# Attention of twelve pairs: value products two pairs back, and all turns in one F32 block between the two gate chunks

### Which function is being tuned?

```python
HEAD_DIM = 64; META = 16; WINDOW = 128        # 256 tokens and 16 meta tokens, width 1024

def window_sink_attention(q, k, v, sink):     # branch A: 8 query heads, 2 key heads
    ...
    s = jnp.concatenate([s_meta, s_win], axis=-1)
    m = jnp.maximum(jnp.max(s, axis=-1, keepdims=True), sk)
    p = jnp.exp(s - m)
    p = (p / (jnp.sum(p, axis=-1, keepdims=True) + jnp.exp(sk - m))).astype(v.dtype)
    o = (jnp.einsum('bnhgqm,bmhd->bnqhgd', p[..., :META], vm)
         + jnp.einsum('bnhgqk,bnkhd->bnqhgd', p[..., META:], vb))

def neighbourhood_attention(q, k, v, rpb):    # branch B: 8 heads, keys near the query on a 4 x 64 grid
    ...
    s_win = jnp.einsum('brcqhd,brckhd->bhrcqk', qg, kg).astype(jnp.float32) * scale + bias[None]
    p = jax.nn.softmax(jnp.concatenate([s_meta, s_win], axis=-1), axis=-1).astype(v.dtype)
```

### What was edited?

The scores of pair s, then a gate chunk, then one block (value products of pair s-2, both turns of pair s-1, the units of the meta tokens), then the second gate chunk. The second turn goes through bank 4 and the meta copies through bank 5, which held scores of pair s; the meta units go through bank 3. So the block waits for the logits of pair s, and the scores of the next pair wait for the copies out of banks 4 and 5. VectorE and ScalarE take their copies in the matching order.

```diff
@@ PE
                 def scores_pair(p):
...
-                    if p > 0:
-                        pe.wait_ge(logits_ready, l * 48 + 4 * p)
+                    if p >= 2:
+                        pe.wait_ge(probsT_dve, l * (2 * PAIRS) + 2 * p - 2)
@@ turn1
-                    pe.wait_ge(probsT_act, l * (2 * PAIRS) + 2 * p + 1)
...
-                            pe.transpose(PS[:, 6, kt * SEQ + qt * P:kt * SEQ + (qt + 1) * P],
+                            pe.transpose(PS[:, 4, kt * SEQ + qt * P:kt * SEQ + (qt + 1) * P],
...
-                    if p > 0:
-                        pe.wait_ge(o_lo_done, l * PAIRS + p)
...
-                        mm = pe.transpose(PS[0:PARTS, 7, qt * P:(qt + 1) * P], p_meta[:, p % 2, qt, :], ident)
+                        mm = pe.transpose(PS[0:PARTS, 5, qt * P:(qt + 1) * P], p_meta[:, p % 2, qt, :], ident)
@@ pv
                     pe.wait_ge(probsT_dve, l * (2 * PAIRS) + 2 * p + 2)
+                    if p > 0:
+                        pe.wait_ge(o_lo_done, l * PAIRS + p)
@@ the steps of PE
-                for s in range(PAIRS):
...
-                    scores_pair(s)
-                    if s == 0:
-                        gate(0)
-                        gate(1)
-                    else:
...
-                        turn0(s - 1)
-                        gate(2 * s)
-                        turn1(s - 1)
-                        gate(2 * s + 1)
...
-                        pv(s - 1)
+                def full_precision_part(s):
+                    if s < PAIRS:
+                        pe.wait_ge(logits_ready, l * 48 + 4 * s + 4)
+                    if s >= 2:
+                        pv(s - 2)
+                    if s > 0:
                         turn0(s - 1)
+                        turn1(s - 1)
                     if s in units:
                         m_scores(units[s])
                     if s - 1 in units:
+                        pe.wait_ge(m_probs_ready, l * 3 + units[s - 1] + 1)
                         m_turn(units[s - 1])
                     if s - 2 in units:
                         m_pv(units[s - 2])
+                for s in range(PAIRS):
...
+                    scores_pair(s)
+                    gate(2 * s)
+                    full_precision_part(s)
+                    gate(2 * s + 1)
+                full_precision_part(PAIRS)
...
-                turn0(PAIRS - 1)
-                pe.wait_ge(logits_ready, l * 48 + 48)
                 for u, (m, n) in enumerate(BRANCH_ORDER):
                     s = u // 2
                     if u == 2:
-                        turn1(PAIRS - 1)
-                    if u == 3:
                         pv(PAIRS - 1)
@@ VectorE
+                def second_half(s):
+                    if s > 0:
+                        turned1(s - 1)
+                        meta_probs_rest(s - 1)
                     if s >= 2:
                         pair_lo(dve, l, s - 2)
+                    if s in units:
+                        m_logits(units[s])
+                    if s - 2 in units:
+                        m_lo(dve, l, units[s - 2])
+                for s in range(PAIRS):
+                    if s - 1 in units:
+                        m_rden(units[s - 1])
+                    for b in range(2):
+                        logits_pair(s, b)
                     if s > 0:
                         part_lo(2 * s - 1)
...
                     rden_pair(s)
                     gate_out(2 * s)
...
                     if s < PAIRS - 1:
                         score_lo(s + 1)
+                    second_half(s)
                     part_lo(2 * s)
                     gate_out(2 * s + 1)
+                part_lo(2 * PAIRS - 1)
+                second_half(PAIRS)
@@ ScalarE
+                def second_half(s):
                     if s >= 2:
                         pair_hi(act, l, s - 2)
                     if s > 0:
                         turned0(s - 1)
+                        meta_probs(s - 1)
+                    if s - 1 in units:
+                        m_turned(units[s - 1])
+                    if s - 2 in units:
+                        m_hi(act, l, units[s - 2])
...
                     if s < PAIRS - 1:
                         score_hi(s + 1)
-                    if s - 1 in units:
-                        m_exp(units[s - 1])
-                    if s > 0:
-                        meta_probs(s - 1)
+                    second_half(s)
                     for j in (2 * s, 2 * s + 1):
                         split_hi(cb + (c + j + AHEAD), (sl + c + j + AHEAD) % RING)
+                    if s in units:
+                        m_exp(units[s])
+                second_half(PAIRS)
```

More of the change, by code:

```diff
@@ L503, in m_out @@
         def m_out(a, m):
-            return a[:, 4 * m:4 * m + 4, SEQ:L], PS[:, 6, 0:64].rearrange("p (t i) -> p t i", t=4)
+            return a[:, 4 * m:4 * m + 4, SEQ:L], PS[:, 3, 0:64].rearrange("p (t i) -> p t i", t=4)
         def m_hi(act, l, m):
@@ L1093, in meta_probs @@
                     act.wait_ge(turned1_out, l * PAIRS + p + 1)
-                    act.activation(pt_meta[0:PARTS, :], PS[0:PARTS, 7, 0:SEQ], ACT.Copy).then_inc(probsT_act, 1)
+                    act.activation(pt_meta[0:PARTS, :], PS[0:PARTS, 5, 0:SEQ], ACT.Copy).then_inc(probsT_act, 1)
                 def m_exp(m):
@@ L1111, in m_turned @@
                     if m == 1:
-                        act.activation(PTm[PARTS:PARTS + META, 0:192], PS[0:META, 6, 0:192], ACT.Copy).then_inc(m_probsT, 2)
+                        act.activation(PTm[PARTS:PARTS + META, 0:192], PS[0:META, 3, 0:192], ACT.Copy).then_inc(m_probsT, 2)
                         return
-                    act.activation(PTm, PS[:, 6, 0:256], ACT.Copy).then_inc(m_probsT, 1)
-                    act.activation(PTm2[PARTS:PARTS + META, :], PS[0:META, 6, 256:384], ACT.Copy).then_inc(m_probsT, 1)
+                    act.activation(PTm, PS[:, 3, 0:256], ACT.Copy).then_inc(m_probsT, 1)
+                    act.activation(PTm2[PARTS:PARTS + META, :], PS[0:META, 3, 256:384], ACT.Copy).then_inc(m_probsT, 1)
                 def load_bias(p):
@@ L1143, in _ @@
                         turned0(s - 1)
-                    if s == PAIRS:
-                        break
+                        meta_probs(s - 1)
[4 more added lines that the diff above has]
+                for s in range(PAIRS):
+                    if s == 7 and units:
+                        meta_queries(2)
                     for b in range(2):
@@ L1177, in _ @@
                     if s == 1:
-                        meta_probs(PAIRS - 1)
                         pair_hi(act, l, PAIRS - 1)
@@ L1884, in m_scores @@
                         if m != 1:
-                            mm = pe.matmul(PS[r:r + 64, 6, 0:L], q_meta[r:r + 64, m // 2, :],
+                            mm = pe.matmul(PS[r:r + 64, 3, 0:L], q_meta[r:r + 64, m // 2, :],
                                            qk[r:r + 64, (R_KA, None, R_KC)[m], :], start=True, stop=True)
@@ L1888, in m_scores @@
                         for t in range(4):
-                            mm = pe.matmul(PS[32 * b:32 * b + META, 6, META * t:META * t + META], qk[r:r + 64, R_QB + t, SEQ:L],
+                            mm = pe.matmul(PS[32 * b:32 * b + META, 3, META * t:META * t + META], qk[r:r + 64, R_QB + t, SEQ:L],
                                            qk[r:r + 64, R_KB + t, P:KEY_TURN], start=True, stop=True)
@@ L1896, in m_turn @@
                         for t in range(4):
-                            mm = pe.transpose(PS[0:META, 6, 48 * t:48 * t + 48], Sm[0:48, META * t:META * t + META],
+                            mm = pe.transpose(PS[0:META, 3, 48 * t:48 * t + 48], Sm[0:48, META * t:META * t + META],
                                               ident[0:48, 0:48])
@@ L1900, in m_turn @@
                         for kt in range(2):
-                            pe.transpose(PS[:, 6, kt * P:(kt + 1) * P], Sm[:, kt * P:(kt + 1) * P], ident)
-                        mm = pe.transpose(PS[0:META, 6, 256:384], Sm[:, SEQ:L], ident)
+                            pe.transpose(PS[:, 3, kt * P:(kt + 1) * P], Sm[:, kt * P:(kt + 1) * P], ident)
+                        mm = pe.transpose(PS[0:META, 3, 256:384], Sm[:, SEQ:L], ident)
                     mm.then_inc(m_turned_out, 1)
@@ L1911, in m_pv @@
                                 vc = v_column(1, t, b)
-                                mm = pe.matmul(PS[64 * b:64 * b + 64, 6, META * t:META * t + META], v_tok[PARTS:PARTS + META, 2, vc:vc + 64],
+                                mm = pe.matmul(PS[64 * b:64 * b + 64, 3, META * t:META * t + META], v_tok[PARTS:PARTS + META, 2, vc:vc + 64],
                                                PTm[PARTS:PARTS + META, 48 * t + 32 * b:48 * t + 32 * b + META], start=True, stop=True)
@@ L1918, in m_pv @@
                                 probs = PTm[:, kt * P + 64 * b:kt * P + 64 * b + 64] if kt < 2 else PTm2[r, 64 * b:64 * b + 64]
```

(76 more changed lines are left out.)

### Where does the old version spend its time?

How to read it: one execution, slowest core, us unless ns; L and a number is a source line. 1 busy time by engine, 2 the same in 40 slices (tenths; PEclk the granted TensorE clock), 3 DMA queues, 4 the chain that set the end, 5 groups by cost and what they waited for, 6 DMA issues and landing times.

```text
span 1616.9 us, 33694 instructions
## 1 busy us (share of the span) xinstructions
PE 1602.5 (99%) x12534; PEld 1532.3 (95%) x12534; DVE 1199.5 (74%) x2007; ACT 918.9 (57%) x1527; POOL 313.7 (19%) x357
## 2 busy tenths in 40 slices
PE   8999999999999999999999999999999999999998
PEld 8998888899999998989999999999999898999998
DVE  7678888886655698878866657666569887887754
ACT  5567889854444566665544434444347666554543
POOL 1031222110001126424300010000103642520001
PEclk9999999999999999999999999999999999999999
DMA  8455999845544543434554455545445343555553
GB/s 290 144 179 187 340 347 367 309 148 171 179 170 171 175 151 114 145 106 169 187 177 170 171 180 173 178 169 180 172 161 179 114 158 129 179 199 185 186 186 136
DMA packets 88506, 300.27 MB, mean 186 GB/s; under 512 B 9552, under 2 KB 16720, under 8 KB 88016
## 3 DMA queue, kind: packets, MB, share of 16 engines
q1 hardware_dynamic: 84048, 295.93, 52.4%
q10 hardware_dynamic: 4352, 2.88, 0.7%
HBM read 297.43 MB, written 1.34 MB: 185 GB/s over the span
## 4 chain that ended last, share of the span: by engine, by line
PE 96%; DVE 2%; ACT 1%; DMA 0%; issue 0%; SPq 0%; DVEq 0%; ACTq 0%
PE PS L1217 25%; PE PS L1219 25%; PE PS L1218 25%; PE PS L1683 3%; PE PS L1682 3%; PE PS L1681 3%; PE PS L1876 1%; PE PS L1828 1%; PE PS L1844 1%; PE PS L1854 1%; PE PS L1226 1%; PE PS L1627 0%; PE PS L1228 0%; PE PS L1227 0%; PE PS L1406 0%; DVE w_lo L2035 0%
## 5 line engine op out<-in xcount | busy, mean ns | idle before, releaser
L2035 DVE TENSOR_TENSOR w_lo<-raw,w_hi 128x1024 fp32r<-128x1024 f32 x486 | 617.9, 1276 | 200.4 <-ACT w_hi L657 139.8
L1217 PE MATMUL PS<-x_hi,w_hi 128*128 128x272 f32 (+1 forms) x2320 | 672.8, 290 | 3.4 <-DVE x_lo L2040 1.7
L1219 PE MATMUL PS<-x_hi,w_lo 128*128 128x272 f32 (+1 forms) x2320 | 663.7, 286 | 0.0
L1218 PE MATMUL PS<-x_lo,w_hi 128*128 128x272 f32 (+1 forms) x2320 | 661.6, 285 | 0.0
L1217 PEld LDWEIGHTS PS<-x_hi,w_hi 128*128 128x128 f32 x2320 | 438.0, 189 | 9.1 <-issue 4.3
L1218 PEld LDWEIGHTS PS<-x_lo,w_hi 128*128 128x128 f32 x2320 | 438.5, 189 | 0.3
L1219 PEld LDWEIGHTS PS<-x_hi,w_lo 128*128 128x128 f32 x2320 | 437.7, 189 | 0.0
L657 ACT ACTIVATE w_hi<-raw 128x1024 fp32r<-128x1024 f32 x326 | 339.7, 1054 | 135.8 <-PE PS L1219 123.0
L661 ACT ACTIVATE w_hi<-raw 128x1024 fp32r<-128x1024 f32 x160 | 169.7, 1061 | 223.4 <-PE PS L1219 223.3
L1217 PE MATMUL PS<-a_hi,w_hi 128*128 128x272 f32 (+1 forms) x1024 | 292.3, 285 | 0.0
L1219 PE MATMUL PS<-a_hi,w_lo 128*128 128x272 f32 (+1 forms) x1024 | 292.2, 285 | 0.0
(11 more groups left out here) (409 smaller groups left out, 1883.7 us busy)
## 6 DMA issues: line engine op xcount, KB each, us to landing
raw<-stream SPq DMA_DIRECT2D x486, 512.0 KB, 3.3
G<-stream SPq DMA_DIRECT2D x60, 512.0 KB, 5.5
biasB<-rpbz ACTq DMA_DIRECT2D x16, 176.0 KB, 3.4
G<-b1mats SPq DMA_DIRECT2D x2, 1024.0 KB, 5.8
raw<-stream SPq DMA_DIRECT2D x6, 256.0 KB, 5.7
h<-xT SPq DMA_DIRECT2D x4, 272.0 KB, 4.7
mat<-mats SPq DMA_DIRECT2D x1, 1080.0 KB, 5.0
out<-qk SPq DMA_DIRECT2D x3, 256.0 KB, 2.4
```

Of the source, the lines that this page charges most:

```text
L1217: pe.matmul(ps, hi, rh, start=first, stop=False)
L1218: pe.matmul(ps, hi, rl, start=False, stop=False)
L1219: return pe.matmul(ps, lo, rh, start=False, stop=last)
L2035: dve.tensor_tensor(w_lo[:, slot, :], raw_at(n) if isinstance(n, int) else raw[:, slot, :], w_hi[:, slot, :].bitcast(F32), ALU.subtract).t ...
```

### How long did it take before?

| What | Value |
|---|---|
| Time, median of 3 | 1619.22 us |
| Profiled execution | 1618.68 us, span 1616.9 us |
| TensorE matmuls busy | 1602.5 us (99%) |
| Weight loads busy | 1532.3 us (95%) |
| VectorE busy | 1199.5 us (74%) |
| ScalarE busy | 918.9 us (57%) |
| GpSimd busy | 313.7 us (19%) |
| Chain that ended last | TensorE 96%, VectorE 2%, ScalarE 1% |
| Granted TensorE clock | 0.998 of full |

### Faster or slower?

Run time stayed within half a per cent, up by 0.24%.

The changed kernel takes 1622.75 us (median of 11 runs, the lowest 1621.57) against 1619.15 us for the kernel before in the same comparison: a ratio of 1.0024, with a 95% interval of 1.0016 to 1.0032. It is 3.6 us slower. One of the 11 runs took 4025.31 us; it was in the slow state, nothing on record tells its cause, and the ratio leaves it out. The profiled execution took 1624.18 us with a span of 1622.4 us.

The account below looks back on a forecast made before the run. TensorE was taken to bound the attention stretch of both layers, so only its own sequence or waits could move the end. From 1619.2 us, minus 5.5 for switches, minus 2 for waits, plus 1.5 for lateness: 1613.2, range 1608.5 to 1618.5.

Parts of the forecast that it names:

- The main term: TensorE's switches between split-product and plain F32 matmuls, attention of both layers: 0.25 us saved per step, 5.5 us in all.
- the three marks that were to be saved: Two exits from plain F32 work and one entry out of the scores, per step: 0.08 + 0.08 + 0.09 us.
- The waits: TensorE's waits in both attention stretches: transpositions come a gate chunk later, so 2 of 2.6 us come back.
- VectorE's lateness: Four logits tiles must be out one chunk after the scores; fits by half a microsecond or less, 1.5 us booked.
- the strongest way to a slower kernel: VectorE late in most steps, TensorE standing 0.6 us before each block: 13 us against 7.5 gained, about 1625; slower 0.09.

### Why was the prediction wrong?

The forecast was 1613.2 us, 6 us faster; the kernel became 3.6 us slower (1622.75 against 1619.15), outside the range of 1608.5 to 1618.5.

**What bounds the stretch.** That TensorE bounds it, and that only its own sequence and its waits can move the end, held. A step from one pair's scores to the next went from 8.63 to 8.84 us with no wait in either.

**The main term, which failed.** The forecast took a start distance of 0.20 to 0.21 us behind the transpositions and beside the scores as the price of switching between split products and plain F32 ones, and counted 0.25 us saved per step, 5.5 us in all, by gathering the plain ones into one block. That kind of switch costs nothing on one tile (a tile is the part of TensorE's array that a matmul uses): the last transposition takes 0.03 us instead of 0.11, and the gate behind it 0.20 instead of 0.12. With four transpositions moved out of the block into the middle of a gate chunk, one plain visit more in each of 22 steps, the kernel took 1622.43 us, the same as without the move. So of the three marks that were to be saved, the one behind the transpositions was no cost. The other two, between value products and scores and between scores and transpositions, were real, 0.2 and 0.15 us for both their sides, but they belong to the change of tile, and the new order pays that price in other places.

**The main cause of the slowdown.** TensorE loses up to 0.2 us at each change of tile, about 0.1 on the last matmul ahead and 0.05 to 0.1 on the first behind. The change moved the scores (64 rows) from between value products (64 columns) and transpositions to between two gate chunks (128 x 128), and so made four changes of tile per step out of three. Gates to scores shows 0.21 and 0.23 us where 0.12 is usual, scores to gates 0.22 and 0.22. The added change costs 0.21 us per step (8.84 against 8.63 us), about 4.1 us in the 20 steps that have it, ten in each layer. Four measurements carry this. With the value products put beside the scores, so that one costly entry went, the kernel took 1620.6 us instead of 1622.75, though it then had two plain F32 blocks per step. With the value products made in two visits instead of one it took 1628.92 us, 0.31 us per added visit. With the transpositions visited twice, on the gates' tile, it stayed at 1622.43. And the kernel before, with nothing changed but the scores and the first four transpositions swapped, lost 0.21 us per step too (8.84 against 8.63 us), and 2.05 us in its second layer, where its waits stayed as they were. The Trainium skill, page TensorEngine Tiling (Array Packing), section Key Properties, says of this: "Changing tiling mode (not just tile) drains the TensorE". The traces agree in that a loss stands at each such change, and give its size, 0.15 to 0.2 us for both sides; that it is a drain is not something that a start time shows.

**Not counted: the meta tokens' units.** In layer 0 the units for the meta tokens' own queries (small products on 64 rows and fewer, or 64 columns and fewer, and some transpositions) moved from between value products and scores, where the tile changed anyway, to behind the full-tile transpositions. The last transpositions of a step and what follows them, before the change:

```profile
637.63 0.38 PE L1860 MATMUL PS<-mat,p_meta 128*96 128x128 f32 x2
637.77 0.37 PE L1217 MATMUL PS<-x_hi,w_hi 128*128 128x272 f32 x1
```

And after it, where a unit follows:

```profile
639.49 0.38 PE L1857 MATMUL PS<-mat,p_meta 128*96 128x128 f32 x2
639.80 0.48 PE L1888 MATMUL PS<-qk 64*16 64x16 f32 x16
640.21 0.39 PE L1218 MATMUL PS<-x_hi,w_hi 128*128 128x272 f32 x1
```

The two transpositions take 0.31 us against 0.14; 0.08 of the difference is only the short last transposition of before, and 0.1 is a change of tile. Layer 0 grew by 2.52 us and layer 1, which has no units, by 1.43. In visible waits layer 0 got back 0.8 us and layer 1, with the lateness named below, 0.6. That leaves about 1.3 us for the units, an estimate from these four numbers. No run moved the units alone.

**The waits.** 2 us of them were to come back: the waits of 0.7 and 0.5 us in layer 0 and 0.7 and 0.7 in layer 1 did go, and 0.4 + 0.6 us of new wait came in the branch products, for the last pair. The size was nearly right, 1.6 us, in part by luck: one of the four waits, 0.7 us in layer 1, was for a gate output, and the forecast's reason, that the transpositions come later, doesn't account for its going.

**VectorE's lateness**, by which the block of value products and transpositions would have to wait for the logits, was booked at 1.5 us and named as the strongest way to a slower kernel. It all but failed to come. The view of waits has none ahead of the block in either layer; the one place that start times show is about 0.24 us in the second step of layer 1. So the kernel became slower by another way than the one feared.

**The sum with the right terms:** 4.1 us for the tile changes, about 1.3 for the meta units, 0.2 for lateness, minus 1.6 of wait, is 4.0 us; the two stretches grew by 3.95 us in the trace, and the median by 3.6. The term for the units came from the difference of the two layers, so the sum over both is no check of it. Layer 1 alone checks the rest: 2.05 - 0.8 + 0.24 = 1.5 us, where 1.43 was measured.

### What carries over to other kernels?

When small matmuls on half tiles are woven into a stream of full ones, count the changes of tile, not the changes of data type, and let all half-tile work (here scores, value products, and the meta units) stand together, with no full-tile work in between. Between two unlike half tiles there is still a change, as from value products to scores (0.23 us on either side of it, where 0.13 is usual), but one border is saved. No run here put all of it together. A start distance that looks long is a cost only if the sum over the rows on both sides of the border is long too: add up the last matmuls of one kind and the first of the next before a mark is priced. And before work is moved behind a chunk, look at what it sat next to, since two neighbours share one border.

### What did the runs show of the hardware that was not expected?

- A change between the 64-row scores, the 64-column value products and full 128 x 128 matmuls costs 0.15 to 0.2 us, whether both are split products (gates to scores: 0.21 and 0.23 us against 0.12) or not (value products to transpositions: 0.1 us ahead and 0.05 behind).
- Between the full-tile gates and full-tile plain F32 transpositions there is no such cost in either direction: four transpositions and the gate behind them take 0.55 us, their plain sum. The transpositions with 96 columns of output and the gate behind them start as close (0.13 and 0.21 us for two transpositions and a gate) as the ones with 128.
- A wait can hide whole behind 0.95 us of other work: with the scores swapped behind the first four transpositions, 0.7 us of visible wait ahead of these in layer 0 became 6.8.
- A wait can cost more than its length: in that run, after TensorE had stood 1.7 us and then worked 1.4 us, the granted clock was 0.51 over the next 3.4 us (half of full, the lower of its two levels), and one gate chunk took 4.64 us instead of 3.12. One profile shows it; why the clock fell there is not shown.
